# Third x item's first chunk ahead of x's second chunk, and another VectorE order round the state stage, in a hybrid SSD and attention layer on eight cores

## The diff under test

Early part: the weights of item 2 are loaded ahead of x's second and third chunk, and their two halves are made earlier; the first chunk of item 2 is projected before the second chunk of items 0 and 1, in another bank. Own items 2 and 3 are loaded ahead of the memory tokens, and projected after the first chunk of the fourth item. State stage: the first and second half of the last key rotation move behind `scaled`; the low parts of the first two memory items go from GpSimd to VectorE, behind that rotation; `ssd_products` and `ssd_from_state` come one and two units earlier; `y_off` is signalled apart from the sums; `y_turn` and `y_stat` stand inside the last three units. Nothing is left out of the computation.

```diff
 def low_on_dve(n):
-    return n < I_MK
+    return n < I_MK + 2
...
-        pj_order = [(0, 0), (1, 0), (0, 1), (1, 1), (0, 2), (1, 2)] + ev_order[6:] + last_pair
+        pj_order = [(0, 0), (1, 0), (2, 0), (0, 1), (1, 1), (0, 2), (1, 2)] + ev_order[7:] + last_pair
...
-            return 3 * (j % 2) + c
+            return {(2, 0): 5, (1, 2): 7}.get((j, c), 3 * (j % 2) + c)
...
-        TM_S = len(TM) - 2
-        TMB = [6 + i % 2 if i < NT else (5 if i < TM_S else 3, 2)[i % 2] for i in range(len(TM))]
+        TM_S = len(TM) - 3
+        TMB = [6 + i % 2 if i < NT else (2, 5 if i < TM_S else 3)[i % 2] for i in range(len(TM))]
...
             weight(1)
+            weight(2)
             sp.dma_start(flat(g("X1")[:]), ...
             sp.dma_start(flat(g("X2")[:]), ...
-            weight(2)
...
             sp.wait_ge(x_stat, 4)
-            sp.dma_start(g("mr0")[:], memT).then_inc(ld["mem1"], 16)
             direct(2)
             direct(3)
+            sp.dma_start(g("mr0")[:], memT).then_inc(ld["mem1"], 16)
...
-            sp.wait_ge(s_yd, 2)
+            sp.wait_ge(s_yd, 4)
             sp.wait_ge(s_kept, 2)
             (loads of mraw)
...
             (GpSimd)
-            for n in range(I_MK, I_MK + 2):
-                low(n)
...
             (TensorE)
             proj(1, 0)
+            pe.wait_ge(x_rs, 1)
+            proj(2, 0)
             proj(0, 1)
...
             stat(2)
-            proj(2, 0)
+            proj(2, 1)
...
-            proj(2, 1)
             proj(2, 2)
+            pe.wait_ge(pj_ev, evacuated(1, 2))
             turn(0)
-            item(3, 1, (2, 3))
+            proj(3, 0)
+            pe.wait_ge(t_ev, 2)
+            direct(2)
+            direct(3)
+            proj(3, 1)
+            turn(1)
+            proj(3, 2)
...
             (ssd_products)
                 pe.wait_ge(s_past, 1)
-                pe.wait_ge(s_mt, 2)
-                pe.wait_ge(s_xdt, 2)
-                pe.wait_ge(ld["state"], 32)
                 (sums over the past tokens into B[0])
                 m.then_inc(s_p2, 1)
+                pe.wait_ge(s_mt, 2)
+                pe.wait_ge(s_xdt, 2)
+                pe.wait_ge(ld["state"], 32)
...
             for i in range(NT, len(TM)):
+                if i == TM_S:
+                    pe.wait_ge(s_yd, 4)
                 tm_unit(i)
-                if i == NT + 4:
+                if i == NT + 3:
                     ssd_products()
-                if i == NT + 5:
                     ssd_from_state()
                 if i == TM_S:
                     y_turn()
+                if i == TM_S + 1:
+                    y_stat()
...
             scores(1)
-            y_stat()
             probs_turn(0)
...
             (ScalarE)
             x_square(0)
+            high(2)
             x_high(1, 0)
...
-            high(2)
             high(3)
...
             (tm_out)
                 if i == NT:
+                    act.wait_ge(rp_add, 7)
+                if i == NT + 3:
                     act.wait_ge(rp_add, 8)
...
-            for i in range(NT + 3, NT + 5):
-                tm_out(i)
+            tm_out(NT + 3)
             high(I_MK)
             high(I_MK + 1)
             act.wait_ge(s_p2, 1)
             act_f(g("ST")[:], B[0][:, :], ACT.Copy).then_inc(s_st, 1)
-            for i in range(NT + 5, TM_S):
+            for i in range(NT + 4, TM_S):
                 tm_out(i)
...
+            memory_high(0)
             tm_out(TM_S)
             exps(0)
             act.wait_ge(s_yg, 2)
             act_f(g("yq")[:], g("yg")[:], ACT.Square).then_inc(x_sq, 1)
-            memory_high(0)
+            memory_high(1)
             tm_out(TM_S + 1)
-            memory_high(1)
             (rstd into yr)
+            tm_out(TM_S + 2)
...
             (VectorE)
             tree(0)
+            low(2)
             x_low(1, 0)
...
-            low(2)
             low(3)
...
             own_conv(0)
+            gate_evac(0)
+            gate_evac(1)
             evac(2)
...
-                key_first(i)
+                if i < 5:
+                    key_first(i)
...
-            key_second(5)
...
             scaled(T_OWN, P, 0, g("xdt"), g("xdd"), g("sm"))
             scaled(T_S, DS, 1, g("xdts"), g("xdds"), g("sms"))
+            key_first(5)
+            key_second(5)
+            low(I_MK)
+            low(I_MK + 1)
...
-            y_raw(0, P, g("yo"), sm, B[0], B[3], T_OWN)
-            y_raw(1, DS, g("ys"), sms, B[1], B[7], T_S)
+            y_off(0, P, g("yo"), sm, B[0])
+            y_off(1, DS, g("ys"), sms, B[1])
+            y_raw(0, P, g("yo"), B[3], T_OWN)
+            y_raw(1, DS, g("ys"), B[7], T_S)
...
             maxes(0)
+            memory_low(0)
...
             probs(0)
-            memory_low(0)
             memory_low(1)
-            maxes(1)
             dve.wait_ge(x_rs, 5)
             (Y from yg and yr)
+            maxes(1)
             probs(1)
```

More of the change, by code:

```diff
@@ L317, in bank_free @@
         def bank_free(j, c):
+            if (j, c) == (2, 0):
+                return 0
+            if (j, c) == (3, 2):
+                return evacuated(2, 0)
             return evacuated(j - (4 if j >= I_KB else 2), c) if j >= 2 else 0
@@ L636, in stat @@
                 pe.wait_ge(x_sum, c + 2)
[L637 to L641, removed]
+                if c == 0:
+                    pe.wait_ge(dp_ev, 1)
+                else:
+                    pe.wait_ge(x_rs, c + 1)
+                mm(B[6][:, 0:w], ones[:, :], g(f"sq{c % 2}")[:, 0, 0:w], start=True, stop=True).then_inc(x_stat, 1)
             def item(j, m, hook=()):
@@ L656, in turn @@
                 pe.wait_ge(t_ev, 2 * m)
-                if m > 1:
-                    pe.wait_ge(dp_ev, min(2 * m, N_D))
+                if m:
+                    pe.wait_ge(dp_ev, min(2 * m, N_D) if m > 1 else 4)
                 if m == 0:
@@ L679, in _ @@
             proj(0, 2)
-            pe.wait_ge(x_rs, 1)
+            pe.wait_ge(dp_ev, 2)
             proj(1, 2)
             stat(2)
-            proj(2, 0)
+            proj(2, 1)
             pe.wait_ge(x_rs, 4)
@@ L689, in _ @@
             m.then_inc(d_tr, 1)
-            proj(2, 1)
             proj(2, 2)
+            pe.wait_ge(pj_ev, evacuated(1, 2))
             turn(0)
-            item(3, 1, (2, 3))
+            proj(3, 0)
[5 more added lines that the diff above has]
+            proj(3, 2)
             pe.wait_ge(m_sq, 2)
-            pe.wait_ge(dp_ev, 4)
+            pe.wait_ge(t_ev, 4)
             mm(B[7][:, 0:MEM], ones[:, :], g("mr0")[:, 0, :], start=True, stop=True).then_inc(m_st, 1)
@@ L795, in y_turn @@
             def y_turn():
-                pe.wait_ge(s_yd, 2)
+                pe.wait_ge(s_yd, 4)
                 pe.wait_ge(m_rs, 1)
@@ L1143, in x_std @@
                 act.wait_ge(x_stat, c + 2)
-                rstd(g("rs")[:, c0:c0 + w], B[6 + c % 2][:, 0:w], eps6, 1.0 / D, x_rs)
+                rstd(g("rs")[:, c0:c0 + w], B[6][:, 0:w], eps6, 1.0 / D, x_rs)
             nc.scalar.preload_act_table_set("natural_log_exp_and_others")
@@ L1553, in evac @@
                     m.then_inc(pj_ev, 1)
-                    if 3 <= j <= 4 and c == 1:
-                        gate_evac(2 * j - 6)
-                        gate_evac(2 * j - 5)
+                    if j == 4 and c == 1:
+                        gate_evac(2)
+                        gate_evac(3)
                     if j == 5 and c == 1:
@@ L1688, in _, with rope_buffer @@
             rope_second(1, g("rtq"), 1, [(0, NO, 0)], g("Q"))
+            def rope_buffer(i):
+                return g(f"rt{(i + (i > 2)) % 2}")
             def key_rope(i):
@@ L1697, in key_rope @@
                     dve.wait_ge(rp_add, i + 1)
-                rope_products(g(f"rt{i % 2}"), B[pj_bank(ja, c)][:, 0:w], B[pj_bank(ja + 1, c)][:, 0:w], c0, w).then_inc(pj_ev, 2)
+                rope_products(rope_buffer(i), B[pj_bank(ja, c)][:, 0:w], B[pj_bank(ja + 1, c)][:, 0:w], c0, w).then_inc(pj_ev, 2)
             def key_first(i):
-                rope_first(2 + i, g(f"rt{i % 2}"), i // 3, rope_pieces(i % 3), g("KTl"))
+                rope_first(2 + i, rope_buffer(i), i // 3, rope_pieces(i % 3), g("KTl"))
             def key_second(i):
-                rope_second(2 + i, g(f"rt{i % 2}"), i // 3, rope_pieces(i % 3), g("KTl"))
+                rope_second(2 + i, rope_buffer(i), i // 3, rope_pieces(i % 3), g("KTl"))
             dve.wait_ge(cv_silu, I_K)
@@ L1765, in _, with y_off, y_raw @@
             scaled(T_S, DS, 1, g("xdts"), g("xdds"), g("sms"))
-            def y_raw(i, r, y, m, off, diag, t):
-                lnk(TT(by_head(y[0:r, :]), by_head(off[0:r, :]), bc(m[0:r, 24:32].unsqueeze(2), [r, SH, SP_]), ALU.mult))
+            key_first(5)
+            key_second(5)
+            low(I_MK)
+            low(I_MK + 1)
+            def y_off(i, r, y, m, off):
+                TT(by_head(y[0:r, :]), by_head(off[0:r, :]), bc(m[0:r, 24:32].unsqueeze(2), [r, SH, SP_]), ALU.mult).then_inc(s_yd, 1)
```

(2 more changed lines are left out.)

## The computation

```python
hn = rms_norm(x, g_pre_mix)
z, xbc, dt_raw, q, k, v = jnp.split(hn @ w_in, IN_SPLITS, axis=-1)
xbc, conv_new = causal_conv(conv_buf, xbc, conv_w, conv_b)
xbc = jax.nn.silu(xbc.astype(f32))
...
cb = jnp.einsum('bclgn,bcsgn->bgcls', cm, bm)
y_diag = jnp.einsum('bgrcls,bcsgrp->bclgrp', cb[:, :, None] * lmat, xdt)
...
y_off = jnp.einsum('bclgn,bcgrpn,bgrcl->bclgrp', cm, prev, jnp.exp(acum))
y = (y_diag + y_off).reshape(bsz, l, SSD_HEADS, p)
y = y + d_skip.astype(f32)[:, None] * xh
...
k = rope(k.reshape(bsz, l, ATT_HEADS, 2, ATT_HEAD_DIM), posf)
```

## The kernel as it stood

| | before |
|---|---|
| median of 3 runs | 520.52 us (lowest 519.59) |
| the profiled execution's own time | 518.18 us |
| its span, slowest core | 516.4 us (cores 513.3 to 516.4) |
| PE busy | 486.4 us, 94% |
| DVE busy | 227.1 us, 44% |
| ACT busy | 151.0 us, 29% |
| POOL busy | 54.5 us, 11% |
| chain that ended last | PE 81%, DVE 12%, DMA 2%, ACT 2%, issue 2% |

### Its profile

How to read it: one execution, slowest core, us unless ns; L and a number is a source line. 1 busy time by engine, 2 the same in 40 slices (tenths; PEclk the granted TensorE clock), 3 DMA queues, 4 the chain that set the end, 5 groups by cost and what they waited for, 6 DMA issues and landing times.

```text
span 516.4 us, 8640 instructions; the slowest of 8 cores (513.3 to 516.4 us)
## 1 busy us (share of the span) xinstructions
PE 486.4 (94%) x3667; PEld 466.8 (90%) x3667; DVE 227.1 (44%) x512; ACT 151.0 (29%) x301; POOL 54.5 (11%) x41
## 2 busy tenths in 40 slices
PE   3889999999999998969999999998999999999994
PEld 3789999999999998757789999997989999999994
DVE  2797974662841879065853012423242111111003
ACT  1893652340233004105645351213112000101000
POOL 0000000000000000040764560201020000000000
PEclk9999999999999999888999999999999999999998
DMA  8973605700500006003637474399999999992001
GB/s 219 321 234 101 190 4 173 234 1 1 143 1 0 1 2 187 2 2 123 226 123 254 155 198 174 92 304 347 308 335 330 337 324 339 338 331 81 2 1 46
DMA packets 25926, 84.99 MB, mean 165 GB/s; under 512 B 3328, under 2 KB 6432, under 8 KB 25248
## 3 DMA queue, kind: packets, MB, share of 16 engines
q1 hardware_dynamic: 25888, 84.44, 51.0%
HBM read 80.61 MB, written 3.83 MB: 164 GB/s over the span
## 4 chain that ended last, share of the span: by engine, by line
PE 81%; DVE 12%; DMA 2%; ACT 2%; issue 2%; SPq 1%; DVEq 0%; ACTq 0%
PE bank L1084 17%; PE bank L590 11%; PE bank L591 11%; PE bank L592 11%; PE bank L967 9%; PE bank L1100 8%; PE bank L614 3%; DMA X<-in_xT 2%; PE bank L821 2%; PE bank L767 2%; DVE acc L1566 1%; PE bank L842 1%; DVE KTl L1610 1%; DVE wl L290 1%; DVE N L1485 1%
## 5 line engine op out<-in xcount | busy, mean ns | idle before, releaser
L590 PE MATMUL bank<-N,wh 128*128 128x348 f32 (+1 forms) x232 | 76.5, 330 | 1.6 <-DVE N L1485 1.6
L592 PE MATMUL bank<-N,wl 128*128 128x348 f32 (+1 forms) x232 | 74.4, 321 | 0.0
L591 PE MATMUL bank<-N,wh 128*128 128x348 f32 (+1 forms) x232 | 74.4, 320 | 0.0
L1084 PE MATMUL bank<-Y,s 128*128 128x144 f32 x560 | 68.9, 286 | 0.0
L1084 PEld LDWEIGHTS bank<-Y,s 128*128 128x128 f32 x560 | 68.7, 190 | 0.0
L967 PE MATMUL bank<-Y,s 128*128 128x144 f32 x368 | 46.3, 286 | 0.5 <-ACT Y L1436 0.5
L967 PEld LDWEIGHTS bank<-Y,s 128*128 128x128 f32 x368 | 45.7, 190 | 0.8 <-issue 0.7
L590 PEld LDWEIGHTS bank<-N,wh 128*128 128x128 f32 x232 | 43.6, 188 | 2.2 <-DVE N L1485 1.8
L591 PEld LDWEIGHTS bank<-N,wh 128*128 128x128 f32 x232 | 43.6, 188 | 0.2
L592 PEld LDWEIGHTS bank<-N,wl 128*128 128x128 f32 x232 | 43.6, 188 | 0.0
L290 POOL TENSOR_TENSOR wl<-raw,wh 128x1024 fp32r<-128x1024 f32 x16 | 39.4, 2478 | 27.7 <-ACT wh L280 27.5
(11 more groups left out here) (349 smaller groups left out, 819.6 us busy)
## 6 DMA issues: line engine op xcount, KB each, us to landing
s<-in_wall SPq DMA_DIRECT2D x85, 512.0 KB, 17.7
raw<-in_wall SPq DMA_DIRECT2D x45, 512.0 KB, 9.9
X<-in_xT SPq DMA_DIRECT2D x2, 696.0 KB, 11.5
X<-in_xT SPq DMA_DIRECT2D x1, 1392.0 KB, 16.6
mr<-in_memT SPq DMA_DIRECT2D x1, 1024.0 KB, 6.4
mraw<-in_memT SPq DMA_DIRECT2D x2, 512.0 KB, 6.9
out_mk<-mk SPq DMA_DIRECT2D x1, 1024.0 KB, 6.3
ck<-in_cmk SPq DMA_DIRECT2D x1, 1024.0 KB, 11.9
```

What stands on the lines that cost most here:

```text
L590: mm(out, ah, bh, start=(i == 0), stop=False)
L591: mm(out, ah, bl, start=False, stop=False)
L592: m = mm(out, al, bh, start=False, stop=(i == last))
L1084: m = mm(B[2 * (f % 4) + q][:, 0:NO], late(n)[:, ck(k)], Y[:, k, :], start=(k == 0), stop=(k == KT - 1))
```

## Forecast, written ahead of the run

TensorE was taken to bound the kernel (94% busy). About 12 us lost before against some 9 now, with 1 us from the early part, gave a gain near 4 us: 516.5 us, range 509.5 to 521.

## Timing with the edit

New time over old: 0.9904, so faster.

| | before | changed |
|---|---|---|
| median | 520.18 us (6 runs, lowest 518.18) | 514.62 us (6 runs, lowest 513.99) |
| the profiled execution's own time | 518.18 us | 514.98 us |
| its span, slowest core | 516.4 us | 512.8 us (cores 508.3 to 512.8) |
| DVE busy | 227.1 us | 223.3 us |
| POOL busy | 54.5 us | 49.2 us |

The ratio is 0.9904, with a 95% interval of 0.9885 to 0.9923: the changed kernel takes 1% (5.0 us) less, well inside 2%. Two of the six executions of before (539.46 and 541.58 us) fell into a slower state of the chip, and all ratios here leave such executions out. The profiled execution of before is the fastest of its six, so the two profiles show only 3.2 us of the difference.

The account below looks back on a forecast made before the run.

Parts of the forecast that it names:

- The removed waits: TensorE's waits of 1.6 us (second chunk), 2.4 us (past products) and 4.4 us (first scores) all go as they stand.
- what removed the 2.4 us: Last key rotation (3.4 us) leaves VectorE's way; its last product ends near 204.8, not 207.2, so past products wait less.
- The new wait: TensorE idles some 6 us for the state, ready near 218 us, because the next memory weights are issued after the rotation.
- the transfer: First load SyncE issues after the rotation, needed for ScalarE's second high part: 6.1 us from issue to landing.
- The lower clock: Slower TensorE work behind waits: another 4 us before the change, 2 to 3 us behind the state's wait after it.
- The early part: Work ahead of the state stage: 1 us of the gain.
- The gain: Whole kernel: near 4 us less, giving 516.5 us.
- 12 us lost before: TensorE's three waits (1.6, 2.4, 4.4 us) and 4 us of lower clock in the kernel before, about 12 us.
- the faster scores: Scores need only two 0.7 us products behind the state, not 7 us with a 2.9 us sum beside GpSimd's subtractions.

## Review

### Why the prediction was right in its main mechanism, and where its terms were off

- **Main cause of the measured outcome.** From the start of the state stage to the first transposed probabilities TensorE took 61.4 us before, 58.0 us in the changed kernel, and 49.1 us with one load of memory weights moved. So the change freed about 12 us there and lost 9 us again, in one new wait of 7.3 us and slower work behind it (1.9 us). It moved the last key rotation behind the state stage's scaled products, and SyncE loads the next memory weights only after that rotation, so ScalarE stood for 7.0 us in front of the state's copy. Moving that one load ahead of the wait took the changed kernel from 514.6 to 507.1 us (0.9904 to 0.9769 of the kernel before); putting the rotation back in its old place did the same (508.0 us).
- **The removed waits.** The forecast was that three waits go: 2.4 us (products over the past tokens), 4.4 us (first scores) and 1.6 us (second chunk, in the early part). The first two did; the third became 0.9 us.
- **The step that was wrong: what removed the 2.4 us.** The forecast was that the products over the past wait for less because the rotation leaves VectorE's way. With the rotation back in its old place they started at 202.61 us, without a wait. What freed them is that they no longer stand behind the wait for the last scaled product, which ended at 207.71 us there. So the rotation's move, which made the new wait, brought nothing for it.
- **The new wait.** It was forecast at some 6 us, with the state ready near 218 us and TensorE done near 212. It measured 7.35 us: products done at 212.0 us, copy from 218.7 to 219.3 us. The rotation ended at 209.3 us (forecast 209). The term that was too small is the transfer, from issue to landing: 6.1 us, the shortest of the four loads before, was taken, and the shortest here was 7.0 us. This much is scatter: in the profiled execution the new wait was 5.2 to 7.3 us on the eight cores, and the core shown is the slowest.
- **The lower clock.** It was forecast at another 4 us before and 2 to 3 us after, and measured on the slowest cores. Before, the past products took 7.97 us instead of 6.21, and from the scores to `y_turn` TensorE took 7.98 us instead of 5.38 (with the low parts on VectorE, where the granted clock was 1.00): 4.4 us. After, from `ssd_from_state` to the next unit's evacuation 5.95 us pass (219.32 to 225.27), and 4.01 us where the wait was taken away (211.81 to 215.82), so 1.9 us were lost.
- **The early part.** It was forecast at 1 us; alone it measured 0.8 us (ratio 0.9985, interval 0.9974 to 0.9997).
- **The gain** was forecast near 4 us and the time at 516.5; measured were 5.0 us by the ratio (4.0 to 6.0 by its interval) and 514.62. On the profiled cores TensorE begins the state stage at 185.68 us before and 185.73 us after, and comes to the first transposed probabilities at 247.11 and 243.69 us: 3.5 us from the state stage. With the early part's 0.8 us that is 4.3 us, inside the interval; the two profiles do not show the 0.8 us, as TensorE's first wait, for the first weights, took 9.3 us in that of the changed kernel and 8.8 us in that of before.
- **Luck in the sum.** The forecast's 12 us lost before match the 12.3 us that the state stage alone lost (61.4 against 49.1 us), because errors cancel. They hold the early wait of 1.6 us, although the early part is then added once more as 1 us. And they leave out a fourth wait, 1.2 us ahead of the first transposed probabilities, which is gone with `y_stat` moved ahead into the last units. Without counting the early part twice the forecast's own terms give about 3 us.
- **What the forecast did not see.** It gave the faster scores to two things at once, the separate signal of the first products behind the state and the sums without GpSimd beside them, without asking what one of them is worth. The low parts on VectorE alone, in the kernel before, gave 514.0 us (0.9895), as much as the whole change. In the changed kernel the separate signal and a second unit ahead of the scores cover the same wait again: with the low parts back on GpSimd the sums were slow, and the scores still did not wait. The sums ended at 229.10 us there and the scores began at 229.01 us, so the second unit covers nearly all of it; that the signal alone would do was not tried.

So the parts of the change are worth, by runs: low parts alone 5 to 6 us, early part alone 0.8 us, and the rest of the state stage, with its own new wait in it, nothing on top that the intervals could tell. Without that wait all parts together give 12 us.

### What to carry to other kernels

An operation's end may release more than its readers: before moving one later, look up every list that waits for its semaphore, the list of transfers above all, since a load behind such a wait moves with it and comes back as a wait of its landing time on another engine. When a change removes the same wait in two ways, try each alone; the cheaper one may be the whole gain. And a wait of TensorE can cost more than its length: on the slowest core of the kernel before, the work behind 2.4 and 4.4 us of idle time ran slower by 1.8 and 2.6 us (granted clock 0.88 from 207.4 to 222 us, 0.72 from 228 to 240 us). With the low parts on VectorE the work behind 1.5 us did not, on any of the eight cores (1.00).

### What the runs showed of the hardware

GpSimd's subtraction does not slow VectorE's sum, it holds it. In the kernel before (GpSimd's two subtractions of 222 to 230 us with min/median/max in ns, and VectorE's second sum):

```profile
L290 POOL TENSOR_TENSOR wl<-raw,wh x2: 2382/2585/2788, 223.8 to 226.1; 128x1024 fp32r<-128x1024 f32 x2
```

```profile
228.06 1.40 DVE L1769 TENSOR_TENSOR ys<-ys,xtok 16x512 f32<-16x512 f32 x1
```

The first subtraction runs from 223.78 to 226.16 us, the sum that starts 0.04 us after it ends at 226.72; the second ends at 228.91, and the sum shown ends at 229.46. Each sum ends 0.55 to 0.56 us after GpSimd's instruction, little less than the 0.67 us that it takes alone. With the subtractions back on GpSimd in the changed kernel it was 0.54 us both times. Operations between them that read one operand from a PSUM bank took their usual 0.67 to 0.69 us beside the same subtractions. The Trainium skill states this as a rule in "SBUF — State Buffer", section "SBUF: two separate sides": of a GpSimd instruction that reads SBUF and a VectorE instruction with two SBUF inputs, the one that starts first takes a shared pair of ports as an exclusive lock, for the whole instruction, and the other waits. This trace agrees, with the 0.55 us above. The same subtraction took 1.22 us on VectorE (mean of 14 in the changed kernel) and 2.48 us on GpSimd (mean of 16 in the kernel before).

The gain of the earlier load is not kept in full: on the profiled cores the first maxima of the second head come 9.3 us earlier than in the changed kernel (234.46 against 243.79 us), the spans differ by 7.8 us (505.0 against 512.8). The traces show where it goes, in these 56 products of the feed-forward stage (TensorE's timeline, 364 to 384 us), in the changed kernel and with the load moved:

```profile
375.99 7.20 PE L1096 MATMUL bank<-Y,raw 128*128 128x144 f32 x56 [0.17 <-DVE Y L1922]
```

```profile
366.60 8.73 PE L1096 MATMUL bank<-Y,raw 128*128 128x144 f32 x56 [0.17 <-DVE Y L1922]
```

They begin 9.4 us earlier and end 7.9 us earlier, and 7.9 us it stays to the end. The granted clock was 0.81 from 364 to 368 us and 0.76 from 368 to 372 us with the load moved, and 1.00 under these products in the changed kernel. The two short waits just ahead are the same in both, 0.42 and 0.17 us; what lowered the clock in one and not in the other is not shown. It does not go with the kernel alone: with the load moved six of the eight cores took 7.20 us for these products, and the slowest is one of the other two. With the rotation back it was one core of the eight, again the slowest (8.80 us).
